# Where the last sample's cache pages land, and the order in which a blocked solve opens

**Profile.** How to read it: one execution, slowest core, us unless ns; L and a number is a source line. 1 busy time by engine, 2 the same in 40 slices (tenths; PEclk the granted TensorE clock), 3 DMA queues, 4 the chain that set the end, 5 groups by cost and what they waited for, 6 DMA issues and landing times.

```text
span 1678.8 us, 39886 instructions
## 1 busy us (share of the span) xinstructions
PE 1634.9 (97%) x15034; PEld 1489.2 (89%) x15034; DVE 1154.8 (69%) x2219; ACT 377.5 (22%) x978; POOL 110.7 (7%) x156
## 2 busy tenths in 40 slices
PE   7999999989999999999999999999799999999997
PEld 6999997768887889999999999877698878899997
DVE  7887766778581338887788877567777530688877
ACT  3221015342101312220032210262420033122200
POOL 0000001124000000000000000012320000000000
PEclk9999999999999999999999999999999999999999
DMA  7543734661267453452644547346504683444343
GB/s 270 195 157 151 270 126 148 209 203 62 106 234 274 171 195 137 171 213 97 217 171 156 190 159 260 122 146 216 198 4 182 241 291 121 178 174 169 150 148 110
DMA packets 70152, 293.41 MB, mean 175 GB/s; under 512 B 8577, under 2 KB 35394, under 8 KB 41714
## 3 DMA queue, kind: packets, MB, share of 16 engines
q1 hardware_dynamic: 60386, 235.33, 39.6%
q0 software_dynamic: 9616, 56.16, 9.3%
HBM read 282.86 MB, written 8.59 MB: 174 GB/s over the span
## 4 chain that ended last, share of the span: by engine, by line
PE 89%; DVE 7%; issue 1%; SPq 1%; DMA 0%; ACT 0%; DVEq 0%; ACTq 0%
PE bank L694 48%; PE bank L425 36%; DVE arena L1868 3%; PE bank L1142 3%; PE bank L428 1%; PE bank L889 1%; SPq L505 1%; DVE sq L1868 0%; DVE ring_b L2074 0%; DMA arena<-in_pages 0%; DVE rstd L1912 0%; DVE sq L1886 0%; DVE arena L1883 0%; PE bank L1130 0%; DVE hT L1868 0%
## 5 line engine op out<-in xcount | busy, mean ns | idle before, releaser
L694 PE MATMUL bank<-arena 128*128 128x132 f32 x3104 | 392.5, 276 | 0.0
L694 PEld LDWEIGHTS bank<-arena 128*128 128x128 f32 x3104 | 369.8, 190 | 0.8 <-ACT sq L1568 0.7
L1868 DVE TENSOR_TENSOR arena<-arena 128x512 f32<-128x512 f32 (+6 forms) x467 | 247.5, 530 | 58.1 <-ACT arena L1573 40.2
L1568 ACT ACTIVATE sq<-bank 128x132 f32<-128x132 f32 (+1 forms) x352 | 107.3, 308 | 442.2 <-PE bank L694 439.9
L425 PE MATMUL bank<-arena 64*64 64x64 f32 (+6 forms) x3712 | 189.7, 269 | 12.8 <-DMA arena<-in_pages 6.2
L425 PEld LDWEIGHTS bank<-arena 64*64 64x64 f32 (+3 forms) x3712 | 148.3, 132 | 47.7 <-issue 36.4
L694 PE MATMUL bank<-hT,arena 128*128 128x132 f32 x1344 | 179.0, 276 | 3.4 <-ACT sq L1568 3.4
L425 PE MATMUL bank<-arena,ring_c 128*128 128x264 f32 (+1 forms) x768 | 174.1, 385 | 1.4 <-ACT arena L1544 1.4
L425 PEld LDWEIGHTS bank<-arena,ring_c 128*128 128x128 f32 x768 | 144.8, 190 | 28.8 <-issue 5.4
L694 PEld LDWEIGHTS bank<-hT,arena 128*128 128x128 f32 x1344 | 164.2, 190 | 3.9 <-ACT sq L1568 2.2
L694 PE MATMUL bank<-arena,ring_b 128*128 128x132 f32 x1408 | 166.9, 276 | 0.0
(11 more groups left out here) (178 smaller groups left out, 1669.5 us busy)
## 6 DMA issues: line engine op xcount, KB each, us to landing
ring_c<-in_blocks SPq DMA_DIRECT2D x56, 1024.0 KB, 5.0
ring_a<-in_ffn_gu SPq DMA_DIRECT2D x46, 1024.0 KB, 4.9
arena<-in_ffn_gu SPq DMA_DIRECT2D x40, 1024.0 KB, 4.8
ring_b<-in_ffn_down SPq DMA_DIRECT2D x32, 1024.0 KB, 5.0
arena<-in_pages SPq DMA_DIRECT2D x136, 144.0 KB, 3.6
ring_b<-in_ffn_down SPq DMA_DIRECT2D x16, 768.0 KB, 5.5
arena<-in_mem_k POOLq DMA_DIRECT2D x8, 1024.0 KB, 8.1
arena<-in_mem_v POOLq DMA_DIRECT2D x8, 1024.0 KB, 6.5
```

What stands on the lines that cost most here:

```text
L694: last = nc.tensor.matmul(out, tile_of(weights, k), rhs, start=start and k == 0, stop=stop and k == len(operands) - 1, skip_group_check=True)
L1568: signal(f"copied{k}").by(nc.scalar.activation(out, in_, ACT.Copy), times)
L1868: chain(nc.vector.tensor_tensor(out, a, b, op), out_of(done))
```

**Timings so far.**

| | before |
|---|---|
| median of 3 runs | 1680.43 us |
| profiled execution, its own time | 1680.35 us |
| its span | 1678.8 us |
| PE busy | 1634.9 us (97%) |
| DVE busy | 1154.8 us (69%) |
| ACT busy | 377.5 us (22%) |
| POOL busy | 110.7 us (7%) |
| chain that ended last | PE 89%, DVE 7%, issue 1%, SPq 1% |
| mean granted TensorE clock | 0.992 |

**Computes.**

```python
# per sample: 16 pages of 128 cached rows, found through page_table
ckv_past = cache_ckv[l, page_table].reshape(Bd, past_len, KV_LORA)
kr_past = cache_krope[l, page_table].reshape(Bd, past_len, QK_ROPE_DIM)
s_past = einsum('bqhc,bkc->bhqk', q_lat, ckv_past) + einsum('bqhr,bkr->bhqk', q_rope, kr_past)
...
# the recurrence over the prompt, 8 heads of 64
def step(S, inp):
    r_t, w_t, k_t, v_t, kk_t, b_t = inp
    S_kk = jnp.einsum('bhvk,bhk->bhv', S, kk_t)
    S = S * w_t[:, :, None, :] - S_kk[..., None] * b_t[:, :, None, :] + v_t[..., None] * k_t[:, :, None, :]
    return S, jnp.einsum('bhvk,bhk->bhv', S, r_t)
...
bonus = jnp.sum(r_h * k_h * r_k, axis=-1, keepdims=True) * v_h
out = (o + bonus.reshape(B, T, W)) * g
```

**Change tried.** The last sample's pages go to sample 3's home and wait for its values. In the sample loop VectorE's preparations come in another order, the product for the bonus is made at sample 6, and ScalarE scales it ahead of its last copies of attention outputs. In the solve's opening the first products of level 1 come between the other matrices, the filler matmuls there are gone, ScalarE copies the key matrices MK unmasked, and VectorE masks them within level 1. The samples' state steps each come one level later, and GpSimd's wait for the first of them too. ScalarE, not VectorE, makes the carried decays `dcm`, and three memory regions change places.

```diff
-RECORD_OF = (0, 1, 2, 0, 1, 2, 3, 1)
+RECORD_OF = (0, 1, 2, 0, 1, 2, 3, 0)
...
 # SyncE: near pages (GpSimd, far pages: 7: 5 becomes 7: 4)
-                        sp.wait_ge(*signal("pv_ready").at(5))
+                        sp.wait_ge(*signal("pv_ready").at(4))
                         near_pages(7)
...
 # GpSimd
                 for n in range(2, LEVELS):
-                    if n == 2:
+                    if n == 3:
                         wait_apart(pool, signal("state_begun").at(1))
...
 # TensorE, solve()
                 signal("mk_ready").by(pairs(0, 2, Kt))
+                wait_apart(pe, signal("tok_out").at(1))
+                wait_apart(pe, signal("level_ready").at(1))
+                wait_apart(pe, signal("x_out").at(1))
+                times_chunk(0, 1)
                 wait_apart(pe, signal("operands_ready").at(4))
                 wait_apart(pe, signal("mb_out").at(2))
                 signal("mk_ready").by(pairs(1, 4, Kt))
                 wait_apart(pe, signal("at_out").at(2))
                 turn(1, 0, 6)
                 turn(1, 3, 7)
+                wait_apart(pe, signal("mk_out").at(1))
+                wait_apart(pe, signal("level_ready").at(2))
+                wait_apart(pe, signal("x_out").at(2))
+                times_chunk(1, 1)
...
+                wait_apart(pe, signal("y_out").at(1))
+                wait_apart(pe, signal("tok_out").at(2))
+                wait_apart(pe, signal("xt_begun").at(1))
+                both_inverses(0, 1)
+                between(1)
+                wait_apart(pe, signal("y_out").at(2))
+                wait_apart(pe, signal("mk_out").at(2))
+                wait_apart(pe, signal("xt_begun").at(2))
+                both_inverses(1, 1)
+
-                for n in range(1, LEVELS):
+                for n in range(2, LEVELS):
...
-                        if n == 1 and T == 1:
-                            keep_warm(3, 3)
...
 # ScalarE
+                act.wait_ge(*signal("rk_ready").at(1))
+                for j in range(NJ):
+                    run(bonus[:, j, :], logw[:, j, :], done="rkr_ready" if j == NJ - 1 else None, scale=v("r_k", j))
                 for j in range(NJ):
                     act.wait_ge(*signal("omla_ready").at(j + 1))
                     run(mixT[:, NJ + j, :], bank[UV_BANKS[j]][:, 0:NT], done="omla_out")
-                act.wait_ge(*signal("rk_ready").at(1))
-                for j in range(NJ):
-                    run(bonus[:, j, :], logw[:, j, :], done="rkr_ready" if j == NJ - 1 else None, scale=v("r_k", j))
...
+                def keys_out(T):
+                    act.wait_ge(*signal("mk_ready").at(T + 1))
+                    for o in range(2):
+                        run(MK[T][:, o].rearrange("p j a t -> p (j a t)"), bank[2 + 2 * T + o][:, 0:512],
+                            done="mk_out" if o else None)
+
+                def carried(n):
+                    at = CHUNK * n - 1
+                    for j in range(NJ):
+                        run(dcm[n - 1][:, j, :], c("blk"), done="dcm_ready" if j == NJ - 1 else None,
+                            scale=din[:, j, at:at + 1])
...
-                tokens(0, 4)
+                tokens(0, 2)
+                keys_out(0)
+                times_out(0, 1)
+                keys_out(1)
+                tokens(2, 2)
+                times_out(1, 2)
+                tokens(4, 2)
...
+                    carried(n - 1)
...
 # VectorE, sample loop
                     if m == 3:
-                        tt(flat(kk), flat(kk), flat(w2), ALU.mult)
+                        stt(flat(kc), flat(w1), 1.0, flat(kc), ALU.add, ALU.mult)
                     if m == 4:
-                        stt(flat(kc), flat(w1), 1.0, flat(kc), ALU.add, ALU.mult)
-                        dve.wait_ge(*signal("pv_ready").at(4))
+                        tt(flat(iclr), flat(iclr), flat(kk), ALU.mult)
+                    if m == 5:
+                        dve.wait_ge(*signal("pv_ready").at(5))
                         decays(0)
-                    if m == 5:
-                        tt(flat(iclr), flat(iclr), flat(kk), ALU.mult)
                         decays(1)
                     if m == 6:
...
+                        tt(flat(logw), flat(rr), flat(kc), ALU.mult, "rk_ready")
                         rises(0)
...
 # at sample 3 the last evict and shift come after normalise, not before the turned probabilities
-                    if b in (1, 2):
-                        inverse(2 * b - 2)
+                    if b == 1:
+                        inverse(0)
+                        inverse(1)
+                    if b == 2:
+                        inverse(3)
+                    if b == 3:
+                        for n in late:
+                            evict(n)
+                            shift(n)
                     prepare(b)
...
                     if b == 1:
+                        inverse(2)
                         evict(tiles[1])
                         shift(tiles[1])
+                    if b == 2:
+                        tt(flat(kk), flat(kk), flat(w2), ALU.mult)
...
 # VectorE, after the attention
                 falls(1, Kt, kc)
-                tt(flat(logw), flat(rr), flat(kc), ALU.mult, "rk_ready")
...
 # VectorE, solve
-                masked(0)
-                begin(0)
-                masked(1)
-                begin(1)
+                def keys_masked(T):
+                    dve.wait_ge(*signal("mk_out").at(T + 1))
+                    both = MK[T].rearrange("p o j a t -> p (o j) (a t)")
+                    tt(both, both, over(c("mk"), P, H, 2 * CHUNK), ALU.mult, "mk_masked")
+
                 for T in range(2):
+                    masked(T)
+                    begin(T)
                     tt(X[T], X[T], over(c("eye"), P, H, CHUNK), ALU.add, "x_out")
-                for T in range(2):
-                    dve.wait_ge(*signal("mk_ready").at(T + 1))
-                    for o in range(2):
-                        tt(MK[T][:, o].rearrange("p j a t -> p j (a t)"),
-                           bank[2 + 2 * T + o][:, 0:512].rearrange("p (j n) -> p j n", j=NJ),
-                           over(c("mk"), P, NJ, 2 * CHUNK), ALU.mult, "mk_out" if o else None)
                 dots()
-                step_samples(0)
                 for n in range(1, LEVELS):
...
                         tt(flat(XT[T]), flat(XT[T]), bank[3 * T + 2][:, 0:512], ALU.subtract, "xt_out")
-                    if n < 4:
-                        step_samples(n)
+                        if n == 1:
+                            keys_masked(T)
                     if n < 5:
-                        at = CHUNK * n - 1
-                        tt(dcm[n - 1], over(c("blk"), P, NJ, P), din[:, :, at:at + 1].broadcast_to([P, NJ, P]), ALU.mult)
+                        step_samples(n - 1)
```

More of the change, by code:

```diff
@@ L143 @@
                          "sample_out rwkv_mixed gn_scaled gn_inverse bonus_out memg_ready ms_less_max "
-                         "ms_prob_ready m_max_ready m_prob_ready at_out mb_out mk_out mq_out state_begun ckv_tok_ready",
+                         "ms_prob_ready m_max_ready m_prob_ready at_out mb_out mk_masked mq_out state_begun ckv_tok_ready",
     "scalar_milestones": "kk_squared kk_rooted decay_ready iclr_ready sv_decay sv_tok_ready s_shares gd_ready gate_out gn_squared gn_rooted omla_out o_rows ms_exp_ready "
-                         "m_exp_ready m_pt_out v_out ms_outputs ms_rows m_prob_t_out wt_out mo_out first_copied rkr_ready dinv_ready",
+                         "m_exp_ready m_pt_out v_out ms_outputs ms_rows m_prob_t_out wt_out mo_out first_copied rkr_ready dinv_ready mk_out dcm_ready",
 }
@@ L300, in build @@
         r = Region(arena, RECORDS_AT, RECORDS_AT + JS * REC)
+        dinv = r.take(NJ, SEQ)
+        Bt = r.take(NJ, SEQ)
+        Kt = r.take(NJ, SEQ)
+        dcm = [r.take(NJ, P) for _ in range(3)]
+        r = Region(arena, RECORDS_AT + JS * REC, RECORDS_AT + 2 * JS * REC)
         AR = r.take(NJ, 2, SEQ)
@@ L303, in build @@
         din = r.take(NJ, SEQ)
[L304 to L309, removed]
+        dcm += [r.take(NJ, P)]
         r = Region(arena, MIX, RECORDS_AT)
@@ L583, in _ @@
                                signal("proj_ready").at(18) if b == 6 else
-                               signal("pv_ready").at({3: 1, 4: 2, 5: 3, 7: 5}[b]))
+                               signal("pv_ready").at({3: 1, 4: 2, 5: 3, 7: 4}[b]))
                     _, numbers = nc.values_load_multi_w_load_instructions(
@@ L1185, in solve, with times_chunk, both_inverses @@
                 against(1, 6)
+                def times_chunk(T, n):
+                    for j, o, cc in each_tile():
+                        m = NJ * o + j
+                        last = mm(bank[3 * T][rows_of(cc), cols_of(m)], Ml[T][rows_of(cc), m, :],
+                                  X[T][rows_of(cc), m, :])
+                    signal("y_ready").by(last)
+                def both_inverses(T, n):
+                    if n < LEVELS - 1:
```

(44 more changed lines are left out.)

**After the run.** The kernel needs nearly the same time, 0.46% more.

| | before | after |
|---|---|---|
| median of 20 runs | 1680.81 us (1674.53 to 1687.68) | 1688.37 us (1683.21 to 1702.36) |
| profiled execution, its own time | 1680.35 us | 1689.99 us |
| its span | 1678.8 us | 1688.0 us |
| PE busy | 1634.9 us | 1640.5 us |
| DVE busy | 1154.8 us | 1149.4 us |

The changed kernel is slower: the ratio of its time to that of the kernel before is 1.0046 (95% interval 1.0035 to 1.0057), some 7.7 us by the medians. The forecast was 10 us faster.

The account below looks back on a forecast made before the run. The prediction took TensorE to bound the stretch around the change, idle only in a few short waits. Pages 4.8 us plus opening 5.6 us made 10.4 us, from 1680.4 to 1670 us, range 1662 to 1679.

Parts of the forecast that it names:

- the sum: Whole kernel: 4.8 us from the pages plus 5.6 us from the solve's opening, 10.4 us saved over both layers.
- The step that failed: Later levels of the solve: TensorE runs 448 matmuls in 13.28 us unbroken, so VectorE's savings there bring nothing themselves.
- The pages: TensorE's waits for sample pages: issuing the last sample's pages a sample earlier saves 4.8 us over both layers.
- The opening: Solve's opening: ScalarE's key copies, later masks and dropped fillers save 3.4 us per layer, 2.8 kept, 5.6 over both.
- The way to slower that was named: Later levels: without the filler TensorE's clock stays lower, 13 us lost against 10 won, about 1683 us; slower 0.07.

**Why the prediction was wrong.**

**The main cause was not in the sum: the samples' state steps came one level later.** The last step, 2.29 us and two small operations, then stands ahead of VectorE's bonus products at the end of the levels. TensorE waits 1.97 us per layer for these, and behind the wait its granted clock falls (0.83 from 410 to 420 us, 1.00 in the old kernel); 3.7 and 3.9 us are lost. With the steps alone put back the changed kernel fell from 1688.4 to 1680.2 us; with nothing but the steps moved the old kernel rose by 0.70% (0.54 to 0.87). In the profiled executions this is also the largest part: attention took 0.56 and 1.52 us longer up to VectorE's first masks, the solve's opening took 1.63 us less and 0.23 more, and the end of the levels 3.66 and 3.92 more. That is 2.6 us in the first layer and 5.7 in the second.

**The step that failed.** The forecast argued that TensorE runs 448 matmuls without a break in the later levels, so that VectorE's work there counts for nothing. That stretch ends at 405.6 us; the levels end more than ten microseconds later, and there TensorE waited for VectorE already in the old kernel, 0.35 us. VectorE had slack inside the levels and none at their end. The forecast applied its argument to the work taken from VectorE (the carried decays) and put the state steps, which move towards the end, at nothing without a reason.

**The pages: right mechanism, half the size on the old kernel.** Forecast: 2 to 3 us of the 3.2 us wait per layer, 4.8 in all. With nothing but the page home moved the kernel gained 0.16% (0.05 to 0.27), 2.7 us. The last sample's wait fell to 1.0 us per layer, but TensorE then waited 1.0 us for the sample before it, too. That fits DMA engines which were 0.99 busy from 330 to 340 us already in the old kernel. In the changed kernel, undoing the move cost 5 us by the medians, but there the attention as a whole came out longer all the same (0.56 and 1.52 us).

**The opening: forecast 5.6 us, measured nothing.** The new opening alone gave a ratio of 1.0003 (0.9985 to 1.0021). In the profiled executions the stretch from the first masks to level 2 shrank from 21.5 to 19.9 us in the first layer, where the old kernel had run part of it at a clock of 0.66; in the second layer, at full clock before, it went from 20.0 to 20.2. The 1.83 us wait and the fillers of 1.60 us did go, but stalls on issue of up to 1.67 us in the middle of groups of matmuls, and waits for VectorE of about 0.4 us, took their place.

**The bonus product's place was not priced either.** Its 1.26 us on VectorE stand between the last scores and the copy of the last sample's turned probabilities, for which TensorE waits 2.5 us per layer. When it was put back, besides the steps, most executions took 1674.6 to 1678.3 us, but the intervals of the ratios overlap; what it costs by itself stays open.

**The way to slower that was named.** It was a lower clock without the fillers, in the levels. The clock did matter, but not there: the 448 matmuls took 13.28 us, as before. Without the fillers some executions took some 14 us more; the two of them that were profiled ran the chunks of the second layer at the lower clock level. With nothing but the fillers taken out of the old kernel, two of 12 executions took 1692.7 and 1696.8 us, at a mean granted clock of 0.983 and 0.981 instead of 0.988 to 0.996. With the fillers back, the steps back and the preparations sooner, the new order takes 1675.0 us and never more than 1678.6.

**What to carry to other kernels.**

When work is moved to "beside" a busy engine, look at the row where that engine next waits for the one that takes the work: slack lies inside a stretch, and its last slot is as good as the critical path. Put such work where its own engine waits anyway: VectorE's preparations in the 2.70 us that it waited for scores, together with the new page home and sample loop, made the old kernel 0.37% faster (1674.9 us, ratio 0.9963). And a filler does more than fill; take it out by itself first, over a dozen executions, because the cost may show in only a few.

**What the runs showed of the hardware.**

TensorE's instruction stream can stall by itself. The stalls put down to issue lie inside groups of matmuls for which the program has no wait, mostly at the same instruction in both layers (after 7 of 32, say), and last from 0.2 to 1.7 us. Three matmuls taken out, or moved to a place further ahead, move them. In the traces of the new opening, between the places where they occur lie 122, 123 or 870 matmul records, with as many weight loads, or sums of these: about equal steps of the program, 870 being about seven times 124. In the changed kernel:

```profile
377.49 0.97 PE L425 MATMUL bank<-arena 64*64 64x128 f32 x25 [0.92 <-issue]
...
1207.96 0.97 PE L425 MATMUL bank<-arena 64*64 64x128 f32 x25 [1.67 <-issue]
```

The Trainium skill, "Runtime: NRT & Kernel Launch", section "Instruction fetch mechanics", says that an engine's instruction memory is refilled in blocks of 16 KiB and that crossing a block is mostly hidden. The profile's page fits the size on one of its two instruction queues: 85 packets and 1.39 MB, 16.4 KB each. That the stalls are such crossings fits their places and steps but is argued, not shown. If they are, most are hidden here, too: the 448 matmuls of 64x64 tiles run without a break over more than three such steps, and what sets apart the few that stall is open.

A busy TensorE can stay at its lower clock level. In the two long executions that were profiled it was granted 0.50 for some 26 and 32 us from the second layer's chunks on, though busy in all of them. One of the two ran the first layer's chunks at 1.00 after a stall of 0.60 us at the same place, against 0.65 in the second layer, and the execution with the state steps alone put back ran the second layer's at 1.00 after one of 0.62. What decides between the two levels is open.
